# Decoder step: the head loop's weight tiles scaled by ScalarE during the mixer, staged through SBUF

**Profile.** The page is one execution under the profiler, slowest core; times in us unless marked ns, Lnnn a source line. Parts: engine busy times, 40 slices in busy tenths (PEclk is TensorE's granted clock), DMA queues, the critical chain, the costliest instruction groups (busy, mean ns, idle before and its releaser), DMA issues.

```text
span 919.0 us, 22782 instructions
## 1 busy us (share of the span) xinstructions
PE 836.7 (91%) x8516; PEld 701.0 (76%) x8516; DVE 534.5 (58%) x1039; ACT 342.4 (37%) x728; POOL 224.5 (24%) x130
## 2 busy tenths in 40 slices
PE   3799999999999999698888989899888898897998
PEld 3799999999999899475665757667566575664998
DVE  4554544545436522747758578585695856946642
ACT  4333233332214444335244353443534525345210
POOL 2244443343203022213221322213222132220000
PEclk9999999999999999999999999999999999998999
DMA  7445444454543854298989999999999999993212
GB/s 212 118 135 160 132 142 134 139 160 146 152 121 90 284 160 148 71 371 268 354 333 321 404 344 348 370 309 403 330 349 383 302 403 353 328 387 125 93 47 104
DMA packets 151908, 218.99 MB, mean 238 GB/s; under 512 B 10911, under 2 KB 93520, under 8 KB 150722
## 3 DMA queue, kind: packets, MB, share of 16 engines
q1 hardware_dynamic: 142258, 211.99, 67.8%
q10 hardware_dynamic: 9088, 4.46, 1.6%
q0 software_dynamic: 528, 2.10, 0.8%
HBM read 207.87 MB, written 23.22 MB: 251 GB/s over the span
## 4 chain that ended last, share of the span: by engine, by line
PE 71%; DVE 14%; SPq 5%; issue 4%; DMA 3%; ACT 1%; DVEq 0%; POOL 0%; ACTq 0%; POOLq 0%
PE psum L1311 39%; PE psum L1337 10%; PE psum L1468 7%; DVE page_ring L1085 5%; PE psum L1281 4%; PE psum L1575 3%; SPq L403 2%; PE psum L1530 2%; PE psum L1508 1%; DVE probs_odd L1155 1%; DMA w_raw<-in_a_w_in 1%; DMA page_ring<-in_cache_k 1%; DMA w_raw<-in_a_w_out 1%; SPq L395 1%; DVE tiny L1146 1%
## 5 line engine op out<-in xcount | busy, mean ns | idle before, releaser
L1311 PE MATMUL psum<-xn_high,w_high 128*128 128x256 f32 x992 | 227.8, 311 | 17.4 <-DVE page_ring L1085 14.5
L1311 PE MATMUL psum<-xn_low,w_high 128*128 128x256 f32 x992 | 214.3, 298 | 0.0
L1311 PE MATMUL psum<-xn_high,w_low 128*128 128x256 f32 x992 | 214.1, 298 | 0.0
L1311 PEld LDWEIGHTS psum<-xn_high,w_high 128*128 128x128 f32 x992 | 166.8, 192 | 50.5 <-issue 30.0
L1311 PEld LDWEIGHTS psum<-xn_low,w_high 128*128 128x128 f32 x992 | 168.9, 191 | 0.0
L1311 PEld LDWEIGHTS psum<-xn_high,w_low 128*128 128x128 f32 x992 | 168.9, 191 | 0.0
L1085 DVE STREAM_TRANSPOSE page_ring<-page_ring 128x1024 f32<-128x1024 f32 x128 | 148.7, 1210 | 2.0 <-DMA page_ring<-in_cache_k 1.6
L569 POOL TENSOR_TENSOR w_raw<-w_raw,gains 128x1024 f32<-128x1024 f32 x32 | 62.1, 1944 | 206.6 <-DMA w_raw<-w_scratch 123.1
L931 DVE TENSOR_TENSOR w_low<-w_raw,w_high 128x1024 fp32r<-128x1024 f32 x32 | 41.1, 1283 | 87.8 <-ACT w_high L647 87.8
L578 POOL TENSOR_TENSOR w_low<-w_raw,w_high 128x1024 fp32r<-128x1024 f32 x22 | 52.4, 2383 | 142.9 <-ACT w_high L698 142.9
L546 POOL TENSOR_TENSOR w_raw<-w_raw,gains 128x1024 f32<-128x1024 f32 x30 | 66.7, 2224 | 81.3 <-DMA w_raw<-in_a_w_in 81.3
(11 more groups left out here) (243 smaller groups left out, 1425.6 us busy)
## 6 DMA issues: line engine op xcount, KB each, us to landing
page_ring<-in_cache_k SPq DMA_DIRECT2D x256, 256.0 KB, 5.7
page_ring<-in_cache_v SPq DMA_DIRECT2D x128, 512.0 KB, 9.0
w_raw<-in_a_w_in SPq DMA_DIRECT2D x32, 512.0 KB, 4.1
w_raw<-w_scratch SPq DMA_DIRECT2D x24, 512.0 KB, 11.3
w_scratch<-in_kv_w SPq DMA_DIRECT2D x16, 512.0 KB, 4.9
sample_scores<-suffix_scratch SPq DMA_DIRECT2D x8, 1024.0 KB, 10.8
w_scratch<-in_b_w_in SPq DMA_DIRECT2D x8, 512.0 KB, 4.8
w_raw<-in_a_w_out SPq DMA_DIRECT2D x4, 1024.0 KB, 5.1
```

The costliest lines, as they stand in the source:

```text
L1311: mm = pe.matmul(PS[:, bank + h, 0:c.stop - c.start], w[:, k, :], x[:, k, c], start=(k == 0 and n == 0), stop=(k == KT - 1 and n == 2))
```

**Timings so far.**

| | us |
|---|---|
| median of 3 runs (lowest, highest) | 923.91 (919.48, 924.89) |
| profiled execution | 920.97 |
| its span | 919.0 |
| TensorE busy | 836.7 (91%) |
| VectorE busy | 534.5 (58%) |
| ScalarE busy | 342.4 (37%) |
| GpSimd busy | 224.5 (24%) |
| mixer | 29.4 to 237 |
| out projection, second norm | 237 to 300 |
| query phase | 300 to 375 |
| head loop | 383 to 847 |
| merge and last projection | 847 to 919 |

**Reference program.**

```python
def _rmsnorm(x, g):
    r = lax.rsqrt(jnp.mean(xf * xf, axis=-1, keepdims=True) + EPS)
    return (xf * r).astype(x.dtype) * g
b, c, u, z = jnp.split(_rmsnorm(x, g) @ w_in, 4, axis=-1)          # layer 0
k, v, f = jnp.split(_rmsnorm(h, kv_norm) @ w_kv, [1024, 2048], -1)  # shared keys, values
q, z = jnp.split(_rmsnorm(x, b_norm) @ w_in, 2, axis=-1)            # layer 1
x + (attend(q) * silu(z)) @ w_out
```

**Modification.** In the mixer the three copies become, for each tile: a load into one of three staging tiles in SBUF (`STG`, laid over slots 8, 0 and 1 of the page ring, which are unused then), eight ScalarE copies of 128 x 128 with the norm weight as scale, and a store to `w_scratch`. The key and value tiles of head pair 0 are no longer staged (22 tiles in place of 24); they are loaded directly and scaled by GpSimd as before. In the head loop GpSimd's `scale_b` is gone, and ScalarE rounds as soon as the load has landed (`high_w`). The tiles in `w_scratch` are shifted by one: row 3i+1 and 3i+2 hold the values and keys of pair i+1.

```diff
+    STG = [place(f"w_stage{q}", [P, KT, P], over=slot(n)) for q, n in enumerate((8, 0, 1))]
-        def gather_w(i, q):
-            w, col = ((wkv, i + KT), (wkv, i), (wqz, i + KT))[q]
-            sp.dma_start(w_dram[bass.ds(3 * i + q, 1), :, :].rearrange("a p (k n) -> (a p) k n", k=KT),
-                         w[:, :, bass.ds(col * P, P)]).then_inc(s_wst, 16)
+        def stage(i, q):
+            w, col = ((wqz, i + KT), (wkv, i + 1 + KT), (wkv, i + 1))[q]
+            sp.wait_ge(s_wst[q], 16 * i)
+            sp.dma_start(STG[q][:, :, :], w[:, :, bass.ds(col * P, P)]).then_inc(s_stg[q], 16)
+        def store(i, q):
+            sp.wait_ge(s_scl, 3 * i + q + 1)
+            sp.dma_start(w_dram[bass.ds(3 * i + q, 1), :, :].rearrange("a p n -> (a p) n"),
+                         STG[q][:, :, :].rearrange("p k n -> p (k n)")).then_inc(s_wst[q], 16)
+        def mixer(i, first, last):
             for q in range(4):
+                if not (last and q >= 2):
+                    sp.wait_ge(a_split, 4 * i + q + 1)
+                    load_a(i + q // 2, (q + 2) % 4)
+                if q < 2 and not first:
+                    store(i - 1, q + 1)
+                if first and q == 0:
+                    sp.wait_ge(s_xt, NT)
+                if first and q == 1:
+                    sp.wait_ge(s_cs, H)
+                if q < 3 and not (last and q):
+                    stage(i, q)
+                if q == 3:
+                    store(i, 0)
...
-        sp.wait_ge(s_cs, H)
+        for q in range(1, 3):
+            sp.wait_ge(s_wst[q], 16 * (KT - 1))
...
-                load_pair_w(0, n - KT, (0, 1, 1)[n - KT])
+                if n < KT + 2:
+                    load_w(wkv, (D, 0)[n - KT], n - KT)
+                else:
+                    sp.wait_ge(s_wst[0], 16 * KT)
+                    load_pair_w(0, 0, 1)
...
         def heads(i, last):                       # GpSimd
-            scale_b(1, 6 + 2 * i, G_B)
             low_b(KT + 3 * i + 2, 1)
             pool.wait_ge(b_rr, i + 1)
             pool.tensor_tensor(KN_T[:, :], KN_T[:, :], RR[:, :], ALU.mult).then_inc(b_normed, 1)
             if not last:
-                scale_b(0, 6 + i, G_KV)
                 low_b(KT + 3 * i + 3, 0)
-                scale_b(1, 7 + 2 * i, G_KV)
...
+                if q < 3 and not (last and q):    # ScalarE, mixer: after q = 0's copies, after q = 1's rounding,
+                    act.wait_ge(s_stg[q], 16 * (i + 1))          # and in front of q = 2's Silu
+                    for k in range(KT):
+                        g = (G_B, G_KV, G_KV)[q] + k
+                        scaled = act.activation(STG[q][:, k, :], STG[q][:, k, :], ACT.Copy, scale=GAIN[:, g:g + 1])
+                    scaled.then_inc(s_scl, 1)
...
+        def high_w(slot, count):
+            act.wait_ge(b_raw[slot], 16 * count)
+            act.activation(WH[:, slot, :, :], WR[:, slot, :, :], ACT.Copy).then_inc(b_high, 1)
...
+        dve.wait_ge(s_wst[0], 16 * KT)            # VectorE, ahead of the second norm
```

More of the change, by code:

```diff
@@ L286, in build @@
     s_hld = sem("h_loaded")
-    s_wst = sem("w_rows_stored")
+    s_stg, s_wst = ([sem(f"{name}_{kind}") for kind in ("gate", "values", "keys")] for name in ("w_staged", "w_stored"))
+    s_scl = sem("w_tiles_scaled")
     s_out = sem("outputs_stored")
@@ L342, in _ @@
             load_a(0, q)
-        def gather_w(i, q):
-            w, col = ((wkv, i + KT), (wkv, i), (wqz, i + KT))[q]
-            sp.dma_start(w_dram[bass.ds(3 * i + q, 1), :, :].rearrange("a p (k n) -> (a p) k n", k=KT),
-                         w[:, :, bass.ds(col * P, P)]).then_inc(s_wst, 16)
-        def mixer(i, last):
-            for q in range(4):
[L352 to L362, removed]
+        def stage(i, q):
[7 more added lines that the diff above has]
+        def mixer(i, first, last):
+            for q in range(4):
+                if not (last and q >= 2):
[11 more added lines that the diff above has]
+                    store(i, 0)
+        mixer(0, True, False)
+        with sp.Fori(1, KT - 1) as i:
+            mixer(i, False, False)
+        mixer(KT - 1, False, True)
         def load_slab(w, col):
@@ L445, in _ @@
                          f_dram[2 * m:2 * m + 2, SEQ:TOK].unsqueeze(1).to_broadcast([2, NQ, NS])).then_inc(s_ck, 16)
-        sp.wait_ge(s_wst, 16 * 3 * KT)
         for n in range(4, KT + 3):
@@ L470, in values @@
                 sp.wait_ge(b_split, KT + 3 * i + 1)
-                load_pair_w(i + 1, 0, 0)
+                load_pair_w(i, 1, 0)
             for n in range(NPG):
@@ L478, in values @@
                     sp.wait_ge(b_split, KT + 3 * i + 3)
-                    load_pair_w(i + 1, 1, 1)
+                    load_pair_w(i, 2, 1)
         def next_turn(i, last):
@@ L492, in next_turn @@
                     sp.wait_ge(b_split, KT + 3 * i + 5)
-                    load_pair_w(i + 1, 2, 1)
+                    load_pair_w(i + 1, 0, 1)
             values(pages, i + 1, last)
@@ L771, in heads @@
             act.activation(SQ[:, SEQ:TOK], sa, ACT.Square).then_inc(b_dact, 1)
-            high_b(KT + 3 * i + 2, 1)
+            high_w(1, 6 + 2 * i)
             act.wait_ge(b_ss, i + 1)
@@ L805, in heads @@
             if not last:
-                high_b(KT + 3 * i + 3, 0)
+                high_w(0, 6 + i)
             def block_exp(r):
@@ L840, in heads @@
             if not last:
-                high_b(KT + 3 * i + 4, 1)
+                high_w(1, 7 + 2 * i)
             act.wait_ge(b_zm, i + 1)
```

**Estimate beforehand.** In the head loop GpSimd's third scale holds VectorE and so TensorE; the mixer is TensorE-bound. 11.0 - 1.7 = 9.3 us off 920.97 gives 911.7, plus 2.94 for the median: 914.6 us; range 910.0 to 920.5.

**After the run.** Run time went down by 1.3%.

| | before | changed |
|---|---|---|
| median, us (lowest, highest; runs) | 922.23 (919.48, 924.89; 4) | 910.19 (908.87, 910.83; 4) |
| profiled execution, its span | 920.97, 919.0 | 909.91, 908.0 |

The ratio is 0.987, interval 0.983 to 0.990: faster by 1.3%. The median lies inside the range of 910.0 to 920.5, but only by 0.2 us; it is 4.4 us under the predicted 914.6 and outside the forecast of 913 to 916, in the case "better than 913" that had a chance of 0.12. A second set of four runs of the changed kernel gave 910.99 us and 0.989 (0.985 to 0.993). So 10 to 12 us are gained, where 9.3 were predicted.

What follows compares the result with a forecast made beforehand.

Steps and rivals of the forecast that it cites:

- better than 913: Case, chance 0.12: head 0's 1.7 us come along, or L1146's 1 us a turn, 6 us at most (908.6).
- The cause: Head loop: the third GpSimd scale_b of a turn holds VectorE's L1147; the other two fall where nobody waits.
- The size in a turn: Head loop: TensorE's gap before the first probability block's transposes goes whole, 1.55 us a turn.
- the 0.1 us left over: Head loop: without the third scale_b TensorE could start at 709.9 but is busy until 710.02, so its gap closes fully.
- Of head 0 nothing reaches the end: Head 0's saving is lost waiting for head 1's last key pages, leaving 9.3 of 11.0 us, from heads 1 to 6.
- the 1.7 us of head 0: Head 0's share of the removed TensorE wait, expected to become more waiting for head 1's last key pages.
- The queue: Head loop DMA: missing requests leave 3.3 us a turn unused, more than the 1.55 asked, so turns can shrink fully.
- the sum by that page (4.8 us): Counter-estimate: with a 358 GB/s limit a turn loses only 0.8 us, six turns 4.8; the prediction set it aside.
- the slack at the last page: Head 5's last key page: 1.8 us in hand before VectorE's last transpose, 2.0 us more before TensorE's work.
- the rival: Queue as clock: turns eat 3.8 us of slack until VectorE and TensorE wait for key pages; time 920.1, chance 0.12.
- The mixer: Staging costs nothing: eight scaled copies take 2.4 us against 2.98 us slack before Silu at q = 2, leaving 0.58.
- L1146 and the waits before `probs_odd`: Head loop: low_b stays, so L1146 keeps its 1 us and the second TensorE wait its 1.56 us a turn.

Runs made afterwards that it cites:

- experiment 1: Changed kernel with GpSimd again multiplying the next head's key tile, by one, at the third scale's place; 923.69 us, ratio 1.0016 to the kernel before.
- experiment 2: Changed kernel with GpSimd multiplications by one back for the gate and value tiles, not the key tile; two runs, 916.15 us (0.993) and 913.26 us (0.990).
- experiment 6: Changed kernel with the key tile rounded and its low part subtracted earlier; 908.36 us, 0.984. Halved weight-tile loads: 911.37 us without this move, 906.58 us with it.
- experiment 3: Changed kernel with all three GpSimd multiplications of a turn back, by one, staging kept; 922.09 us, ratio 0.9999 to the kernel before.
- experiment 4: Changed kernel with eight more ScalarE scaled copies into an unused tile at q = 2 of the mixer, ahead of Silu; 928.04 us, ratio 1.007.
- experiment 5: Changed kernel with ScalarE rounding the value tile earlier, right after the v_t copies; 910.02 us, ratio 0.989 to the kernel before.

**Why the prediction held, step by step.**

**The cause.** Right, and shown by putting it back: one operation of GpSimd a turn makes the turn 57.8 or 56.2 us (experiment 1), and the other two do not (experiment 2). The ends that were equal to 0.01 and 0.02 us in the earlier trace rows were enough to name it. The Trainium skill (SBUF — State Buffer, SBUF: two separate sides) has the rule behind it: VectorE operations with two SBUF inputs, or in a fast mode that takes both ports, and a GpSimd operation hold the shared ports one at a time, for a whole instruction. The traces agree on the 128 x 2 operations (0.16 or up to 1.82 us), on L937 (0.81 or 2.17) and on the transposes, which never lengthen.

**The size in a turn.** 1.55 predicted, 1.61 measured. TensorE's gap went whole, as the 0.1 us left over said.

**Head 0.** "Of head 0 nothing reaches the end" held, as far as the runs can tell. TensorE's wait for head 1's last page was 1.65, 0.30 and 0 us in the three executions with the third scaling and 1.48 to 3.09 in the seven without it (2.50 in the one shown above); the means are 0.7 and 2.4. So the 1.7 us of head 0 went into that wait, as predicted, and head 0's turn did not get shorter (the ranges are above).

**The size of the whole.** The number was less right than the mechanism, and that it fell inside the range is in part luck. Six turns at 1.61 us are 9.7 us. Of the 4.4 us between 914.6 and 910.19, 1.7 are that the median of before, with more runs, is 922.2 and not 923.9, and 0.4 are the 0.06 us more in each turn. The other 2.3 us (1.5 in the second set) have no shown cause. The better case of the prediction named head 0 and L1146 as its reasons, and neither came. The two profiled executions differ by 11.0 us: 9.7 of the turns, 1.3 of head 1's scores at the lower clock, and +1.46, -0.69 and -0.77 of stretches that scatter by more than that.

**The queue.** The 3.3 us of missing requests were there to be taken, and the whole gain came. In the six middle turns 366 GB/s pass, more than the 358 that the Trainium skill (DMA: Bandwidth & Descriptors, Specifications) gives as a limit; the sum by that page (4.8 us) falls with it. But the slack at the last page shrank, as the rival had it: VectorE is idle until it lands in heads 1 to 3, where before this was so in head 1 only. The next gain in the loop met it, for 0.36 us in some turns (experiment 6).

**The mixer.** Copies 2.44 us, predicted 2.4; room 1.07 us, predicted 0.58; cost nothing, as said (experiment 3). Twice the copies used the room up and made TensorE wait as long as it says (experiment 4).

**L1146 and the waits before `probs_odd`** stayed, as said; the first turned out to be worth nothing in a turn (experiment 5), the second 1.1 us a turn (experiment 6).

**What was missed:** the second norm, where GpSimd's scalings came to lie over VectorE's work for 1.6 us more than before. I had looked there for the new wait of VectorE alone, and not for what GpSimd does meanwhile.

**What to carry to other kernels.**

If two engines end operations at the same instant again and again, put the suspect back alone with harmless operands: one run then tells cause from company. Moving work off an engine gains only the piece that lies over a wait of the bound engine; here one of three operations carried all that a turn became shorter, and a held VectorE operation elsewhere was free. Read what an edit does to a stage from several executions, for what lies outside it scattered here by more than the edit was worth in one turn. Before a further gain is summed, subtract the small waits that open right behind the one removed (1.56 became 1.13 us), and look for other places where the two engines meet by chance.

**What the runs showed of the hardware.**

GpSimd's 128 x 1024 multiplication (1.9 us) or subtraction (2.4 us) holds even a VectorE operation on 128 x 1 or 128 x 2 elements to its end, a VectorE 128 x 1024 subtraction (1.22 to 2.93 us), and a division by a value per partition (0.48 to 2.16 for two of 128 x 128), but not a 128 x 1024 transpose (1.2 us either way). Where VectorE began first, it was GpSimd's multiplication that lasted longer: 2.47 in place of 1.90 us (at 290.63 in the second run of experiment 2, VectorE's scaling of x beginning at 290.52). The last 15 key pages of head 5's turn took 8.3 to 12.5 us from issue to landing with full weight tiles (median 11.5) and 7.1 to 11.5 with half ones (median 10.5), while the traffic over four turns fell from 369 to 350 GB/s: 5% fewer bytes, and about 1 us in that one turn. What sets the 10 us was not tried.
